# Second layer's first chunk: both weight halves as one run of high products, and an earlier load of its second half

## What was changed

The job order SCHED changes in five places, and two functions with it. Split 14 (ScalarE's and VectorE's share of y0a's second half) goes ahead of pv 1. Split 17 is cut in two: its first pair of tiles is taken behind gemm 14, its second pair behind the transposes. Because a load stands in the queue at the place of its first use, the load of half 17 now comes ahead of those of ada 6 and ada 7. TensorE's function for cv0 runs, in the job gemm 16, the high x high products of both halves and then the high x low products of both halves, and in gemm 17 the low x high products of both. VectorE writes all eight tiles of h1 first; the four subtractions that give the low part of h1 are a job of their own behind split 17's second pair. Half 16 is reported done only in gemm 17.

```diff
--- before.py
+++ after.py
@@ -94,10 +94,10 @@
             ("adv", 4, 1, 0), ("mpv", 3), ("gemm", 11, 1), ("mnt",), ("p", 4), ("p", 5), ("adv", 4, 1, 1),
             ("ptr", 3), ("ptr", 4), ("ptr", 5), ("mnv",), ("mstat",), ("gemm", 11, 2), ("s", 6), ("s", 7),
             ("mnorm",), ("gemm", 11, 3), ("p", 6), ("early", 22), ("mod", 4), ("pv", 0), ("ptr", 6), ("p", 7),
-            ("hbt",), ("ptr", 7), ("y", 4, 8), ("pv", 1), ("early", 24), ("mod", 5), ("pv", 2),
-            ("pv", 3), ("y", 0, 2), ("gemm", 12, 0), ("y", 2, 4), ("gemm", 13, 0), ("split", 14), ("split", 15),
-            ("split", 16), ("gemm", 14, 0), ("gemm", 15, 0), ("ada", 6), ("x1",), ("ada", 7), ("h1t", 0),
-            ("h1t", 1), ("split", 17), ("late",), ("gemm", 16, 0), ("early", 21), ("split", 18), ("split", 19), ("gemm", 17, 0),
+            ("hbt",), ("ptr", 7), ("y", 4, 8), ("split", 14), ("pv", 1), ("early", 24), ("mod", 5), ("pv", 2),
+            ("pv", 3), ("y", 0, 2), ("gemm", 12, 0), ("y", 2, 4), ("gemm", 13, 0), ("split", 15),
+            ("split", 16), ("gemm", 14, 0), ("part", 17, 0), ("gemm", 15, 0), ("ada", 6), ("x1",), ("ada", 7), ("h1t", 0),
+            ("h1t", 1), ("part", 17, 1), ("h1low",), ("late",), ("gemm", 16, 0), ("early", 21), ("split", 18), ("split", 19), ("gemm", 17, 0),
             ("gemm", 18, 0), ("plain", 23), ("gemm", 19, 0), ("gemm", 20, 0), ("gemm", 21, 0), ("gemm", 22, 0),
             ("vnorm",), ("plain", 25), ("gemm", 23, 0), ("gemm", 24, 0), ("plain", 26), ("plain", 27),
             ("gemm", 25, 0), ("spat",), ("gemm", 26, 0), ("plain", 28), ("plain", 29), ("plain", 30),
@@ -568,7 +568,7 @@
                 if name in WHOLE:
                     tokens = slice(P * g, P * g + P)
                 if name == "cv0":
-                    high_first(w, b, hi, lo)
+                    high_first(w, b)
                     return
                 for i in (i for a in parts for i in (2 * a, 2 * a + 1)):
                     k = KH * kh + i
@@ -592,26 +592,27 @@
                 elif g == 3 or name not in WHOLE:
                     last.then_inc(part_done, 1)
 
-            def high_first(w, b, hi, lo):
-
-                for n in range(3):
+            def high_first(w, b):
+
+                for half, n in (((0, 0), (1, 0), (0, 1), (1, 1)) if IS_FIRST[w] else ((0, 2), (1, 2))):
+                    v = w + half if IS_FIRST[w] else w - 1 + half
                     for i in range(KH):
-                        k = KH * HALVES[w][1] + i
+                        k = KH * half + i
                         if n == 0:
-                            pe.wait_ge(w_hi_ready, 2 * w + i // 2 + 1)
+                            pe.wait_ge(w_hi_ready, 2 * v + i // 2 + 1)
                             pe.wait_ge(h1_hi_ready, k + 1)
-                            lhs, rhs = h1_hi, hi
+                            lhs, rhs = h1_hi, w_hi[:, v % SPLIT]
                         elif n == 1:
                             if i % 2 == 0:
-                                low_ready(pe, w, i // 2)
-                            lhs, rhs = h1_hi, lo
+                                low_ready(pe, v, i // 2)
+                            lhs, rhs = h1_hi, low[:, SLOT[("split", v, 0)]]
                         else:
                             if i % 2 == 0:
                                 pe.wait_ge(h1_ready, k // 2 + 1)
-                            lhs, rhs = h1_lo, hi
-                        last = pe.matmul(b[:, :], lhs[:, k, :], rhs[:, i, :], start=IS_FIRST[w] and n == 0 and i == 0,
-                                         stop=IS_LAST[w] and n == 2 and i == KH - 1)
-                last.then_inc(psum_ready if IS_LAST[w] else part_done, 1)
+                            lhs, rhs = h1_lo, w_hi[:, v % SPLIT]
+                        last = pe.matmul(b[:, :], lhs[:, k, :], rhs[:, i, :], start=n == 0 and k == 0, stop=n == 2 and k == KT - 1)
+                    if n == 2:
+                        last.then_inc(psum_ready if half else part_done, 1)
 
             def paired(w, b):
 
@@ -1461,7 +1462,7 @@
                     cc = slice(CH * half, CH * half + CH)
                     v_e.tensor_scalar(xn1[:, cc], xres[:, cc], r, None, ALU.mult).then_inc(xn1_ready, 1)
 
-            def h1_low(half):
+            def h1_out(half):
 
                 b = product(dve, ("h1t", half))
                 dve.wait_ge(mod_ready, 6)
@@ -1469,9 +1470,11 @@
                     k = 4 * half + q
                     v_e.tensor_scalar(h1[:, k, :], b[:, P * q:P * q + P], gain[:, 1, k:k + 1], mod[:, 1, k:k + 1],
                                       ALU.mult, ALU.add).then_inc(h1_exact, 1)
-                for n in range(2):
-                    ks = slice(4 * half + 2 * n, 4 * half + 2 * n + 2)
-                    dve.wait_ge(h1_hi_ready, 4 * half + 2 * n + 2)
+
+            def h1_lows():
+                for n in range(4):
+                    ks = slice(2 * n, 2 * n + 2)
+                    dve.wait_ge(h1_hi_ready, 2 * n + 2)
                     minus(h1_lo[:, ks, :], h1[:, ks, :], h1_hi[:, ks, :]).then_inc(h1_ready, 1)
 
             def v_norm():
@@ -1509,7 +1512,7 @@
                   "conv": conv_tap, "xc": skip, "gtok": gates_add,
                   "lf": log_forget, "cum": a_cols, "arow": running_max, "mcol": m_exponent, "mst": weights_out,
                   "mstat": m_stats, "mnorm": m_norm, "hbt": yb_out, "knorm": qk_norm, "s": softmax_max, "p": probs_norm, "ptr": probs_out, "pv": ya_out,
-                  "y": y_low, "x1": x1_norm, "h1t": h1_low, "late": late_half, "xsel": keep_residual,
+                  "y": y_low, "x1": x1_norm, "h1t": h1_out, "h1low": h1_lows, "late": late_half, "xsel": keep_residual,
                   "gate1": last_gate, "vnorm": v_norm, "spat": spatial_out, "z1": gated})
```

## The program it belongs to

```python
for layer in range(DEPTH):                      # DEPTH = 2
    shift, scale, gate = jnp.split(silu(c) @ ada_w[layer] + ada_b[layer], 3, axis=-1)
    h = _rms_norm(x, ln_g[layer]) * (1.0 + scale[:, None, :]) + shift[:, None, :]
    y = _even_mixer(h, ...) if layer == 0 else _odd_mixer(h, ...)
    x = x + gate[:, None, :] * y

def _odd_mixer(h, w_in, w_out, ln_g, ln_b, ws, bs):      # layer 1
    u, v, z = jnp.split(h @ w_in, [C_WIDTH, 2 * C_WIDTH], axis=-1)
    u = jax.nn.gelu(u)
    v = (_layer_norm(jax.nn.gelu(v)) * ln_g + ln_b)
    ...                                                  # spatial mixing sg of v in chunks of 128 tokens
    return (u * sg * jax.nn.silu(z)) @ w_out
```

## The kernel as it stood

| | us |
|---|---|
| median of 3 runs | 240.81 (240.4 to 242.01) |
| the profiled execution | 241.16 |
| its span on the slowest core | 239.4 |
| spans of the eight cores | 235.1 to 239.4 |
| granted TensorE clock of the cores | 0.909 to 0.927 |

### Its profile

How to read it: one execution, slowest core, us unless ns; L and a number is a source line. 1 busy time by engine, 2 the same in 40 slices (tenths; PEclk the granted TensorE clock), 3 DMA queues, 4 the chain that set the end, 5 groups by cost and what they waited for, 6 DMA issues and landing times.

```text
span 239.4 us, 3263 instructions; the slowest of 8 cores (235.1 to 239.4 us)
## 1 busy us (share of the span) xinstructions
PE 217.5 (91%) x1173; PEld 150.4 (63%) x1173; DVE 158.6 (66%) x324; ACT 111.0 (46%) x191; POOL 27.8 (12%) x58
## 2 busy tenths in 40 slices
PE   0288999997999999999899999999999988999993
PEld 0127777685888585588687979797888255534240
DVE  0336537739759956698987997899889678520412
ACT  2375123446553523479337957434374476423100
POOL 4597000010200000000000020000200000062000
PEclk9997599999888889999899998989998899888899
DMA  6999999999999985949778059607999999999501
GB/s 204 268 326 349 315 356 342 330 338 352 289 264 349 339 312 185 271 146 300 268 257 329 5 171 298 223 11 258 329 234 366 360 329 359 322 355 339 220 1 44
DMA packets 9551, 64.12 MB, mean 268 GB/s; under 512 B 1088, under 2 KB 1216, under 8 KB 2240
## 3 DMA queue, kind: packets, MB, share of 16 engines
q1 hardware_dynamic: 7920, 56.89, 71.1%
q10 hardware_dynamic: 1008, 4.94, 6.2%
q0 software_dynamic: 608, 2.10, 3.4%
HBM read 63.66 MB, written 0.26 MB: 267 GB/s over the span
## 4 chain that ended last, share of the span: by engine, by line
PE 72%; DMA 12%; DVE 9%; ACT 3%; issue 2%; SPq 1%; ACTq 0%; DVEq 0%
PE bank L586 30%; PE bank L634 10%; DMA raw<-ada_first 7%; PE bank L658 6%; DMA raw<-ada 5%; PE bank L531 3%; PE bank L756 3%; PE bank L843 2%; DVE ada_row L1208 2%; DVE low L1140 2%; PE bank L738 2%; PE bank L814 2%; PE bank L799 2%; PE bank L540 1%; DVE bank L1424 1%
## 5 line engine op out<-in xcount | busy, mean ns | idle before, releaser
L1140 DVE TENSOR_TENSOR low<-raw,w_hi 128x1024 fp32r<-128x1024 f32 x40 | 47.0, 1219 | 10.5 <-ACT w_hi L889 10.3
L586 PE MATMUL bank<-w_hi,h_hi 128*128 128x512 f32 x112 | 48.0, 428 | 0.2 <-DVE low L1140 0.2
L586 PE MATMUL bank<-low,h_hi 128*128 128x512 f32 x112 | 46.2, 413 | 0.0
L586 PE MATMUL bank<-w_hi,h_lo 128*128 128x512 f32 x112 | 46.1, 411 | 0.0
L889 ACT ACTIVATE w_hi<-raw 128x1024 fp32r<-128x1024 f32 x40 | 40.0, 1057 | 8.9 <-PE bank L586 5.9
L586 PEld LDWEIGHTS bank<-w_hi,h_hi 128*128 128x128 f32 x112 | 22.7, 202 | 7.6 <-issue 3.4
L586 PEld LDWEIGHTS bank<-low,h_hi 128*128 128x128 f32 x112 | 22.7, 203 | 4.9
L586 PEld LDWEIGHTS bank<-w_hi,h_lo 128*128 128x128 f32 x112 | 22.8, 203 | 4.0
L1208 DVE SCALAR_TENSOR_TENSOR ada_row<-raw,c_pad,ada_row 128x512 f32<-128x512 f32 x28 | 19.1, 745 | 0.0
L889 ACT ACTIVATE ada_row<-bank 128x256 f32<-128x256 f32 (+1 forms) x12 | 5.5, 455 | 29.1 <-PE bank L843 16.4
L634 PE MATMUL bank<-raw,bx_kt 128*64 128x512 f32 x64 | 16.2, 647 | 0.2 <-ACT bx_kt L889 0.2
(11 more groups left out here) (261 smaller groups left out, 357.6 us busy)
## 6 DMA issues: line engine op xcount, KB each, us to landing
raw<-weights SPq DMA_DIRECT2D x28, 1024.0 KB, 14.7
raw<-ada SPq DMA_DIRECT2D x16, 1024.0 KB, 9.6
raw<-ada_first SPq DMA_DIRECT2D x8, 1024.0 KB, 23.2
act<-x_t SPq DMA_DIRECT2D x2, 1024.0 KB, 9.1
act<-weights ACTq DMA_DIRECT2D x1, 1024.0 KB, 5.3
act<-ln_gb POOLq DMA_DIRECT2D x2, 512.0 KB, 13.8
pt_a<-weights ACTq DMA_DIRECT2D x1, 1024.0 KB, 20.6
vals_probs<-weights ACTq DMA_DIRECT2D x1, 1024.0 KB, 11.1
```

Source lines behind the costliest of these rows:

```text
L586: last = pe.matmul(b[:, :], lhs, rhs, start=first and i == 0 and n == 0, stop=final and i == KH - 1 and n == 2)
L1140: return v_e.tensor_tensor(dst, whole, hi.bitcast(F32), ALU.subtract)
```

## Forecast, written ahead of the run

The prediction took the second layer's first transposes to wait for TensorE, and TensorE for the last gate load. +4.0 - 0.3 = +3.7, rounded down to +3.5 for transfer slack: 244.3 us, range 240.6 to 246.6.

## On the chip

The kernel now needs 1.7% more time.

The kernel after took 243.76 us (median of 12 runs, 242.34 to 245.32) against 240.51 us of the kernel before in the same sessions (12 runs, 238.81 to 242.19). The ratio is 1.0173, with a 95% interval of 1.0141 to 1.0206: 1.7% slower, about 4.2 us. In some executions, whatever the kernel, the cores of one die run at a lower granted clock and take longer: here the medians and extremes are over all runs, while every ratio leaves such runs out, which is why this one is larger than the 3.25 us between the two medians.

What follows compares the result with a forecast made beforehand.

Steps and rivals of the forecast that it cites:

- The way in which the time was to be lost: At the second layer's first transposes: TensorE waits for the last gate half, landing later because cv0's second half loads first.
- the term for the later landing: Last gate half, issued at 180.70, takes 14.6 us and lands about 195.3 instead of 190.64, 4.7 us later.
- Every gate load moves back one place, and the moments of issue stay: On the load queue, issue moments follow freed buffers and stay; the last gate half issues at 180.70 instead of 177.90.
- The transposes start 4.0 us later: Second layer's first transposes follow the last gate sums at once, starting some 4.0 us later than 191.68.
- The norm is delayed by 1.6 us by the early subtraction and hides: On VectorE, a 1.2 us subtraction ahead of the y0b eviction may delay the norm 1.6 us, under the longer wait.
- Behind the transposes 0.3 us are gained, no more: From the transposes to chunk cv1, limited by VectorE's subtractions: 9.5 us instead of 9.8, a gain of 0.3.
- TensorE's own idle time there is removed: Between transposes and cv1, TensorE's order by highs removes its own idle, yet cv1 still waits for VectorE; no size given.
- No later wait absorbs the shift: From cv1 on, TensorE has no waits that could absorb a shift.

## Looking back

### Why the prediction was right, and which terms were off

**The forecast and the time.** The forecast was +3.5 us, from 240.8 to 244.3; measured were 243.76 us and, by the ratio, +4.2 us. The way in which the time was to be lost is what the runs show. That the size came out so near is in part luck: the term for the later landing was too large, the lower clock behind the wait had no term, and these two errors cancel in part. And the stage gives 3.4 us of the 4.2, so that some 0.8 us have no place.

**What set the time.** The main cause is the order of the loads. Half 17 of the weights took a place ahead of the four gate loads on one queue whose loads are issued only as buffers come free. The last gate half was issued 5.77 us after the start of gemm 12 instead of 3.06, and landed at 18.58 instead of 15.22 (means of the eight cores). TensorE runs the sums over it ahead of the transposes of the second layer's input, so these began at 20.30 instead of 16.64. With this one order changed in the kernel before, and no job moved, the time rose by 1.86% (interval 0.97 to 2.76); the whole change cost 1.73%. With the rest of the change, but the load in its old place and the first pair of half 17 split behind the transposes, it rose by 0.51% (-0.04 to 1.06). With two halves ahead instead of one it rose by 3.45%.

**Every gate load moves back one place, and the moments of issue stay: right.** The issue moved by 2.71 us, the length of one gemm of twelve products.

**The load takes the landing time of the load it displaces, 14.6 us, so it lands 4.7 us later: mis-sized.** It took 12.8 us in the mean of the cores and landed 3.4 us later. The 14.6 us were those of the highest core; on the other seven the displaced load had taken 12.2 to 13.2 us before the change, mean of all eight 12.9. The rule held, and the number came from one core. In this stage the transfer engines were busy all the time (share 0.97 to 1.05 on core 6 from 186 to 195 us) and three queues shared them: loads of SyncE, ScalarE and GpSimd. The Trainium skill, "DMA: Bandwidth & Descriptors", section "Issuing engines are not separate DMA queues", says that transfers started by these engines run on the same 16 DMA engines and interleave; the trace agrees: from 173 to 192 us on core 6 of the kernel after the three queues took 42.1, 35.8 and 22.0% of the 16 engines' time, and these loads of 1 MB took 11.5 to 14.6 us while 320 to 385 GB/s flowed in all.

**The transposes start 4.0 us later: 3.66 us measured, partly by an error that cancels.** The forecast allowed 0.5 us off for slack and came to 4.0; the load landed only 3.36 us later. It also took the transfer to close this stage, which before it did on five of the eight cores: on the other three the norm was last. And it took the sums and transposes behind the load at their old length. They ran at a lower clock: core 6 was granted 0.53 from 192 to 195 us, after 3 us in which TensorE was busy for 1.01, where before it had 1.00. Its last gate sums took 1.93 us instead of 1.06, and its transposes 1.63 instead of 1.10. Over all cores the sums took 1.74 us instead of 1.22, and the first four transposes 1.11 instead of 0.74. The forecast had no term for this. The Trainium skill, "TensorE: Matmul & The Clock Gate", section "HAM oscillation — how this bites in real kernels", describes just this: a wait for data between bursts of matmuls lets the clock fall, and the next burst starts at the low one. The trace agrees in the direction and the level.

**The norm is delayed by 1.6 us by the early subtraction and hides: right.** It was ready at 17.79 instead of 16.27, 1.53 us later, and the data came later still. On a chip with a higher granted clock it was ready at 17.8 with the early subtraction and at 15.4 without it, 2.4 us apart. The delay hides only as long as the gate load is late. With the last gate sums moved behind the second layer's first chunk, the transposes began right behind the norm, at 18.0, and the time fell from 243.69 to 241.73 us on the same chip, still 1.2% above the kernel before. So the change carries a second cost under the first, and removing one shows the other.

**Behind the transposes 0.3 us are gained, no more: right in size, but the sum of two effects of which one was foreseen.** 9.86 became 9.64. The regrouping gained more: counted from the end of the first four transposes the stretch fell from 9.12 to 8.53 us, and with the old jobs behind the same wait (the load order alone changed) it stayed at 9.12. The lower clock gave 0.37 us of that back in those four transposes. VectorE, and not TensorE's order of products, ends this stretch: the last piece of the chain ahead of cv1 is a subtraction of 1.24 us that ends at 203.26, and cv1 starts at 203.40. Without the early first pair the stretch took 11.0 us.

**TensorE's own idle time there is removed: wrong, and without effect on the sum.** TensorE still waited 1.07 us in this stretch in the mean of the cores, 1.64 before; on core 6 it was 1.60 against 1.86, as the products by highs stop for the last pair of the weights that ScalarE rounds.

**No later wait absorbs the shift: right.** From cv1 to the end of the chain of waits the mean was 35.26 us before and 35.20 after.

### What to carry to other kernels

Where loads go into a ring of buffers on one queue, moving one load forward moves every load between its old and its new place back by one freed buffer. Find the last of these that something waits for, and price that, with the landing times of all cores and not of one. Ask also whether work that nobody needs soon (here the sums for a gate applied at the very end) stands on a busy engine ahead of work that everybody waits for: moved behind it, it cost about 0.8 us instead of a wait of 2.5. And when two delays overlap, undo each alone before crediting either.

### What was not expected of the hardware

A wait of TensorE for data cost more than itself. On core 1 of the kernel after the last gate half took 14.5 us to land; the granted clock was 0.57 from 185 to 189 us, 0.50 from 189 to 195 us, and its last gate sums took 1.94 us, where the same core had needed 1.26 us before the change. It came back to full by itself: on core 6 it was 1.00 from 195 to 201 us. The spread between cores was also larger than thought: one and the same load of 1 MB took 11.5 to 14.5 us on the eight cores of one execution.
